# Raw rows at the head of a two-layer kernel's first stream, and another order of turns and rows in its last feed-forward

### What is the reference?

```python
# first layer, first step: root mean square norm with gain g_mix, then a projection of 7,536 columns
h = x * rsqrt(mean(x * x, -1) + 1e-6) * g_mix
proj = h @ w_in
...
# second layer, last step
h = rms_norm_2(x, mlp_norm_pre[l]) * (1.0 + sc2) + sh2
y = jnp.square(jax.nn.relu(h @ w_up[l])) @ w_down[l]
x = x + g2 * rms_norm_2(y, mlp_norm_post[l])
```

### Which lines change?

In the first stream, x is turned raw, five groups of four transposes ahead of the products and three between the first chunks; gain and parts are taken straight from the accumulators, and the norm's factor is multiplied in when a block leaves them. The squares follow the second chunk, and the parameter block goes. In the feed-forward, the turn of `he` stands after two of the four `up` chunks of the next step, with `up` alternating between two pairs of banks; the last turn stands ahead of the last `down`. The two constant rows are loaded in the last iteration of the ring, and all of the closing row is made before the last four additions.

```diff
-    def rest(self, sp, src, iters, body, split, slots=RING, beside=lambda i, j: None):
+    def rest(self, sp, src, iters, body, split, slots=RING, beside=lambda i, j: None, at_last=lambda: None):
...
+        at_last()
...
+class RawRows:
+    BANKS = 5
...
+    def src(self, k):
+        return self.chip.psum[:, 2 + k // 2 % self.BANKS, k % 2 * S:(k % 2 + 1) * S]
+
+    def sync(self, sp):
+        src = self.chip.dram["x"][0].rearrange("(t p) n -> t p n", p=P)
+        for t in range(T):
+            sp.dma_start(self.x[:, t], src[t]).then_inc(self.x_in[t], 16)
+
+    def pool(self, po):
+        self.chip.nc.gpsimd.memset(self.zero, 0.0).then_inc(self.cleared, 1)
+
+    def load(self, sc):
+        d = self.chip.dram
+        sc.dma_start(self.chip.const[:], d["consts"][:, 0:MAIN]).then_inc(self.loaded, 16)
+        for name, (at, n) in CC.items():
+            src = d[name]
+            if name == "conv_b_2" or len(src.shape) == 2:
+                src = src.rearrange("a (r p) -> (a r) p", p=P)
+            sc.dma_start(self.rows[at:at + n, :], src).then_inc(self.gain_in if name == "g_mix" else self.rows_in, 16)
+        sc.wait_ge(self.loaded, 16)
+        self.chip.warm_root()
+
+    def tensor(self, pe):
+        nc, ident = self.chip.nc, self.chip.c("ident")
+        pe.wait_ge(self.loaded, 16)
+        pe.wait_ge(self.gain_in, 16)
+        nc.tensor.transpose(self.par[:, 0:self.early], self.rows[0:self.early, :],
+                            ident[0:self.early, 0:self.early]).then_inc(self.turned, 1)
+        for t in range(T):
+            pe.wait_ge(self.x_in[t], 16)
+        self.turns(pe, 0, self.BANKS)
+
+    def turns(self, pe, first, end):
+        nc, ident = self.chip.nc, self.chip.c("ident")
+        for g in range(first, end):
+            if g >= self.BANKS:
+                pe.wait_ge(self.split.act_lo, (g - self.BANKS) // 2 + 1)
+            turn(nc, pe, self.chip.psum[:, 2 + g % self.BANKS], ident,
+                 [self.x[:, t, k * P:(k + 1) * P] for k in (2 * g, 2 * g + 1) for t in range(T)], self.x_turned)
+            if g == self.BANKS - 1:
+                pe.wait_ge(self.rows_in, 16 * (len(CC) - 1))
+                pe.wait_ge(self.copied, 1)
+                nc.tensor.transpose(self.par, self.rows[0:NPAR, :], ident[0:NPAR, 0:NPAR]).then_inc(self.turned, 1)
+
+    def part_hi(self, sc, q):
+        if q == 0:
+            sc.wait_ge(self.copied, 1)
+        for k in range(q * KC, (q + 1) * KC):
+            if k % 2 == 0:
+                sc.wait_ge(self.x_turned, k // 2 + 1)
+            ins = self.chip.nc.scalar.activation(self.split.a[0][:, k], self.src(k), ACT.Identity,
+                                                 scale=self.gain[:, k:k + 1])
+            if k % 2 == 1:
+                ins.then_inc(self.split.act_hi, 1)
+
+    def part_lo(self, ve, q):
+        for k in range(q * KC, (q + 1) * KC):
+            if k % 2 == 0:
+                ve.wait_ge(self.split.act_hi, k // 2 + 1)
+            ins = self.chip.nc.vector.scalar_tensor_tensor(self.split.a[1][:, k], self.src(k), self.gain[:, k:k + 1],
+                                                           self.split.a[0][:, k].bitcast(F32), ALU.mult, ALU.subtract)
+        ins.then_inc(self.split.act_lo, 1)
+
+    def gains(self, ve):
+        ve.wait_ge(self.turned, 1)
+        self.chip.nc.vector.tensor_copy(self.chip.cols[:, 0:self.early], self.par[:, 0:self.early]).then_inc(self.copied, 1)
+
+    def columns(self, ve):
+        ve.wait_ge(self.turned, 2)
+        self.chip.nc.vector.tensor_copy(self.chip.cols[:, self.early:NPAR], self.par[:, self.early:]).then_inc(self.copied, 1)
+
+    def square(self, sc):
+        for t in range(T):
+            self.chip.nc.scalar.activation(self.squares[:, t], self.x[:, t], ACT.Square,
+                                           accum_out=self.sums[:, t]).then_inc(self.summed, 1)
+
+    def root(self):
+        root(self.chip.nc, self.mean[:], self.rs[:], self.asked, self.rooted)
+
+    def factors(self, ve):
+        nc, step = self.chip.nc, Steps(ve, self.dve)
+        ve.wait_ge(self.summed, T)
+        step(nc.vector.tensor_reduce(self.mean[:], self.sums, AX.X, ALU.add))
+        step(nc.vector.tensor_scalar(self.mean[:], self.mean[:], 1.0 / D, 1e-6, ALU.mult, ALU.add))
+        inverse_root(nc, step, self.mean[:], self.rs[:], self.tmp[:], self.asked, self.rooted)
+        ve.sem_inc(self.factored, 1)
...
-def load_parameters(chip, x, y, sums, zero, first_weights):
...
+    up_bank = lambda e: (e + 1) % per * T
...
-                sp.wait_ge(split.act_lo, KT // KC)
-                sp.dma_start(bias, row(d["b_ada_2"][:, at_row])).then_inc(rows_in, 16)
-                sp.dma_start(weight[:], row(d[post])).then_inc(rows_in, 16)
-                ring.rest(sp, weights, SLICES // per, body, split, FEW, beside)
+                def rows_late():
+                    sp.wait_ge(split.act_lo, KT // KC)
+                    sp.dma_start(bias, row(d["b_ada_2"][:, at_row])).then_inc(rows_in, 16)
+                    sp.dma_start(weight[:], row(d[post])).then_inc(rows_in, 16)
+
+                ring.rest(sp, weights, SLICES // per, body, split, FEW, beside, rows_late)
...
-                def up(i, j0):
-                    for j in range(n_up):
-                        split.use(pe, j0 + j, i, lambda t, j=j: bank[:, 2 * (j // KC) + t], split.parts,
-                                  j % KC * KC, j % KC == 0, j % KC == KC - 1)
+                def up(i, e, j0, first, end):
+                    for j in range(first, end):
+                        split.use(pe, j0 + j, i, lambda t: bank[:, up_bank(e) + t], split.parts,
+                                  j * KC, j == 0, j == n_up - 1)
...
                 def step(i, e):
-                    up(i, base(e))
+                    up(i, e, base(e), 0, n_up // 2)
+                    pe.wait_ge(added, at(i, e, 4, 1))
+                    turn_he(i, e - 1)
+                    up(i, e, base(e), n_up // 2, n_up)
                     down(i, e, base(e) + n_up)
-                    pe.wait_ge(added, at(i, e, 4, 4))
-                    turn_he(i, e)
 
                 split.begin_tensor(pe)
                 norm.tensor(pe)
-                up(0, 0)
-                turn_he(0, -1)
+                up(0, -1, 0, 0, n_up)
                 steps(pe, step)
+                pe.wait_ge(added, at(rounds, left, 4, 0))
+                turn_he(rounds, left - 1)
...
-                    nc.scalar.activation(act_[:], bank[:, 0:2], ACT.Relu).then_inc(act_done, 1)
+                    nc.scalar.activation(act_[:], bank[:, up_bank(e):up_bank(e) + T], ACT.Relu).then_inc(act_done, 1)
...
                 def step(i, e):
+                    hi(i, base(e), 2, 4)
                     turned_hi(i, e)
-                    hi(i, base(e), 2, 6)
+                    hi(i, base(e), 4, 6)
                     f(i, e, base(e) + 3)
                     hi(i, base(e), 6, one + 2)
...
                 def step(i, e):
+                    lo(i, base(e), 2, 4)
                     turned_lo(i, e)
-                    lo(i, base(e), 2, n_up + 2)
+                    lo(i, base(e), 4, n_up + 2)
                     f(i, e)
...
                 ve.wait_ge(row_made, 1)
                 for b in range(4):
-                    cols = slice(b * NB, (b + 1) * NB)
-                    if b < 2:
-                        lo(rounds, base(left), 2 + b, 3 + b)
                     at_b = slice(b * NB, (b + 1) * NB)
                     vstep(nc.vector.tensor_tensor(gate[:, at_b], bank[:, b], bias[:, at_b], ALU.add))
                     vstep(nc.vector.tensor_tensor(gate[:, at_b], gate[:, at_b], weight[:, at_b], ALU.mult))
-                    add(rounds, left, b, base(left) + b)
+                for b in range(4):
+                    if b < 2:
+                        lo(rounds, base(left), 2 + b, 3 + b)
                     if b:
                         done = slice((b - 1) * NB, b * NB)
                         ve.wait_ge(squared, T * b)
                         vstep(nc.vector.tensor_tensor(out[:, :, done], out[:, :, done], over(gate[:, done], 1, T), ALU.mult))
+                    add(rounds, left, b, base(left) + b)
...
-        norm = Normed(chip, st, tiles(pool[:, 0:T * D]), tiles(pool[:, T * D:]), sums, actT, gain)
+        raw = RawRows(chip, st, tiles(pool[:, 0:T * D]), tiles(pool[:, T * D:]), sums, qkT[0:1, 0:RW_COLS], split, gain)
...
+                raw.sync(sp)
+                ring.first(sp, weights, FEW, 0, split.view)
+                sp.wait_ge(raw.cleared, 1)
                 sp.dma_start(d["proj1"][0:1, DSA_COLS:IN1], qkT[0:1, 0:RW_COLS]).then_inc(zeroed, 16)
-                ring.first(sp, weights, FEW, 3, split.view)
...
+                for slot in range(RING):
+                    pe.sem_inc(ring.free[slot], 1)
                 split.begin_tensor(pe)
-                norm.tensor(pe)
+                raw.tensor(pe)
...
+                        if j == 0:
```

(68 more changed lines are left out.)

### What does the profiler show before the change?

How to read it: one execution, slowest core, us unless ns; L and a number is a source line. 1 busy time by engine, 2 the same in 40 slices (tenths; PEclk the granted TensorE clock), 3 DMA queues, 4 the chain that set the end, 5 groups by cost and what they waited for, 6 DMA issues and landing times. The chain is left out here.

```text
span 3158.3 us, 43182 instructions
## 1 busy us (share of the span) xinstructions
PE 2984.1 (94%) x17312; PEld 2439.1 (77%) x17312; DVE 2155.4 (68%) x2427; ACT 1508.6 (48%) x1829; POOL 260.4 (8%) x134
## 2 busy tenths in 40 slices
PE   7998968998899999998999999999997999999997
PEld 7888956966776678776788878878786888888886
DVE  6779847365899977776458868745666566656666
ACT  4345522243677755554344475555344444444443
POOL 0000002000000000000000000000003333233320
PEclk9999978999999999998999999999998999999999
DMA  7888867087999977772677754664765566666653
GB/s 259 294 266 269 273 230 280 17 333 283 349 374 353 372 258 268 264 259 88 203 225 216 234 165 155 223 223 147 273 227 187 197 215 213 215 205 217 213 200 107
DMA packets 362745, 737.98 MB, mean 234 GB/s; under 512 B 20469, under 2 KB 118882, under 8 KB 353231
## 3 DMA queue, kind: packets, MB, share of 16 engines
q1 hardware_dynamic: 347348, 710.58, 65.8%
q10 hardware_dynamic: 15228, 25.05, 2.2%
HBM read 708.93 MB, written 26.65 MB: 233 GB/s over the span
## 5 line engine op out<-in xcount | busy, mean ns | idle before, releaser
L300 DVE TENSOR_TENSOR moe_w_lo<-ring,moe_w_hi 128x1024 fp32r<-128x1024 f32 x384 | 457.6, 1220 | 132.4 <-ACT moe_w_hi L290 127.7
L300 DVE TENSOR_TENSOR mx_w_lo<-ring,mx_w_hi 128x1024 fp32r<-128x1024 f32 (+1 forms) x288 | 346.7, 1209 | 278.7 <-ACT mx_w_hi L290 275.3
L290 ACT CAST moe_w_hi<-ring 128x1024 fp32r<-128x1024 f32 x384 | 395.4, 1048 | 246.8 <-PE psum L316 242.4
L300 DVE TENSOR_TENSOR mlp_w_lo<-ring,mlp_w_hi 128x1024 fp32r<-128x1024 f32 x256 | 324.9, 1271 | 272.4 <-ACT mlp_w_hi L290 271.4
L290 ACT CAST mx_w_hi<-ring 128x1024 fp32r<-128x1024 f32 (+1 forms) x288 | 296.7, 1036 | 421.2 <-PE psum L316 403.6
L290 ACT CAST mlp_w_hi<-ring 128x1024 fp32r<-128x1024 f32 x256 | 268.3, 1050 | 407.8 <-PE psum L316 400.8
L316 PE MATMUL psum<-mx_w_hi,mx_a_hi 128*128 128x496 f32 (+1 forms) x1024 | 406.5, 397 | 5.2 <-DVE mx_w_lo L300 3.7
L316 PE MATMUL psum<-mx_w_lo,mx_a_hi 128*128 128x496 f32 (+1 forms) x1024 | 398.7, 389 | 0.0
L316 PE MATMUL psum<-mx_w_hi,mx_a_lo 128*128 128x496 f32 (+1 forms) x1024 | 398.5, 389 | 0.0
L316 PE MATMUL psum<-in_w_hi,in_a_hi 128*128 128x314 f32 x768 | 243.9, 318 | 17.1 <-DVE in_w_lo L300 16.9
L316 PEld LDWEIGHTS psum<-mx_w_hi,mx_a_hi 128*128 128x128 f32 x1024 | 193.6, 189 | 57.5 <-issue 12.5
(11 more groups left out here) (615 smaller groups left out, 5738.7 us busy)
## 6 DMA issues: line engine op xcount, KB each, us to landing
ring<-in_w_ada SPq DMA_DIRECT2D x64, 1024.0 KB, 9.3
ring<-in_w_e_gate SPq DMA_DIRECT2D x64, 1024.0 KB, 6.7
ring<-in_w_e_up SPq DMA_DIRECT2D x64, 1024.0 KB, 7.1
ring<-in_w_e_down SPq DMA_DIRECT2D x64, 1024.0 KB, 6.3
ring<-in_w_up SPq DMA_DIRECT2D x64, 1024.0 KB, 5.2
ring<-in_w_down SPq DMA_DIRECT2D x64, 1024.0 KB, 5.1
ring<-in_w_in SPq DMA_DIRECT2D x64, 992.0 KB, 5.5
ring<-in_w_in SPq DMA_DIRECT2D x96, 628.0 KB, 6.4
```

What stands on the lines that cost most here:

```text
L290: self.nc.scalar.copy(self.w[0][:, self._half(j, half), :, 0:cols], self.view[:, slot, ks, 0:cols]).then_inc(self.hi_done, 1)
L300: self.nc.vector.tensor_tensor(self.w[1][:, q, :, 0:cols], self.view[:, j % self.slots, ks, 0:cols], self.w[0][:, q, :, 0:cols].bitcast(F3 ...
```

### What were the times without the change?

| what | value |
|---|---|
| median of 3 runs | 3159.49 us (3158.61 to 3163.03) |
| profiled execution | 3160.18 us, span 3158.3 us |
| TensorE busy | 2984.1 us, 94% |
| VectorE, ScalarE, GpSimd busy | 2155.4, 1508.6, 260.4 us |
| granted TensorE clock, 0 to 25 and 36 to 60 us | 1.00, 1.00 |
| granted TensorE clock, 2400 to 2450 us | 0.77 |
| TensorE busy, 25 to 36 us | 9.85 of 11.00 us |
| TensorE busy, 60 to 120 us; DMA share there | 55.62 of 60.00 us; 0.89 |
| TensorE waits for the first stream's weight remainders, 0 to 420 us | 16.9 us in 16 waits |

### Did it help?

The kernel now needs 0.61% less time.

The changed kernel took 3142.09 us (median of 4 runs, 3141.48 to 3145.29) where the kernel before took 3161.26 us (4 runs, 3158.61 to 3163.18). The ratio is 0.9939, 95% interval 0.9925 to 0.9952: 0.6% faster, by 19 us where 14 were forecast. The profiled executions have spans of 3140.0 and 3158.3 us.

A forecast was written before the change was run, and what follows sets the result against it. The prediction took TensorE to bound both changed stages wherever its operands are there, leaving its waits at each head and VectorE's work behind its last product: 3159.5 - 5 - 8.3 - 0.7 = 3145.5 us, range 3141 to 3153.

The forecast's parts named there:

- The first product near 14 us: First stream's head: raw turns need only x, in by 9.27 us; an estimated 4.7 us later products start, instead of 20.68 us.
- About 5 us net in the head: First stream's head: earlier products, less 2.4 us for three late groups between chunks, plus some 1 us of stalls gone.
- Kept to the end of the stage: First stream: the lead of about 5 us is kept because the weight transfers start earlier too.
- 8.3 us in the feed-forward: Feed-forward's start: chunks loaded earlier let the next `up` follow at once, saving 5.75 + 1.10 + 1.41 us.
- Nothing in the later steps: Feed-forward's later steps: the turn already follows without a gap, so moving it gives nothing.
- The rival: Feed-forward: the turn amid `up` delays weight parts, about 2 us in each of 15 steps, ending at 3175 us; slower 0.03.
- 0.7 us at the end: Kernel's end: eight products of 0.69 us move ahead, but additions wait for squares between; about 0.7 us remains.

### Why the forecast of faster was right, and its size too small

The main cause of the gain is TensorE waiting less in two places. In the head it gained 6.9 us by the second block; in the feed-forward it no longer idles 5.75 us ahead of the first turned slice, and the turn and the step behind it run at full pace, 8.27 us in all. The parts stand apart: the new head alone took 3154.49 us and the new turn alone 3153.09 us against 3163.02 us of the kernel before, 8.5 and 9.9 us; loading the constant rows late and nothing else left the time where it was (ratio 0.9997, 0.9984 to 1.0010).

**The first product near 14 us.** Right: 13.81 us. Raw turns started when x was there, at 9.22 us instead of 14.17. Holding them until the factor was made put the first product at 17.82 us and the second block 3.97 us back. So of the 6.91 us won by the second block, 4.0 are the early turn and 2.9 the rest of the new head: no scaling of x, fewer turns ahead of the products (with all of them there, 1.41 us went), and parts taken straight from the accumulators. What the last is worth by itself no run shows. The way to 13.81 was in part luck: the forecast added up one group of turns, its parts and the first weight chunk, 4.7 us, but TensorE itself was turning all five groups until the first product, twenty transposes at 0.21 us from 9.22 to 13.5 us and then the parameter rows. The parts were there at about the same time: with the turns held back, the product waited 0.18 us for a weight remainder.

**About 5 us net in the head, since three late groups cost 12 x 0.2 = 2.4 us and 1 us of stalls goes.** This step failed, in its size. The 0.2 us per transpose was read from a stretch ahead of the products, where transposes run at half their later pace. Both paces stand within one set of 32, in the trace of the kernel whose only change was the late load of the constant rows and whose head is that of before (us, busy and count of TensorE and of its weight loads for these transposes alone, granted clock, DMA share, GB/s):

```profile
15.00:17.00 2.00, 2.00 (x11) 2.00 (x10) 1.00 0.25 81
17.00:19.00 2.00, 2.00 (x20) 2.00 (x19) 1.00 0.00 0
```

They start 0.21 us apart up to 17.0 us and 0.11 from 17.2 on. In the trace before, the same change of pace comes at 19.8 us, 3.3 us after VectorE had scaled the last rows (16.49), so the scaling does not set it. Nor does the view's 1.00 speak against the clock: the trace's first clock record begins at 17.13 us here and at 19.88 us before, where the pace changes, and earlier stretches are printed as 1.00 for want of a record. That 0.21 us is the price at the lower clock, 1.2 GHz, is therefore inferred from the pace, which doubles there, and not recorded.

Between products a group of four takes 0.35 us to the next product, or 1.05 us for three, and some 1.3 us with the slower second product behind each. The first four chunks took 15.35 us after (13.81 to 29.16) and 15.38 us before (20.68 to 36.06), against 13.88 us for four undisturbed chunks (36.06 to 49.94 in the trace before): the late groups and their side effects cost 1.47 us and the old stalls had cost 1.50, so the net is nothing and the whole 6.9 us stayed. Those stalls were put at 1 us and were 1.5; the late groups were put at 2.4 and were at most 1.47. With all turns ahead of the first product it came 2.8 us later (eight more transposes at 0.21 us, a wait of 0.57 for a bank, four at the faster pace), and half of that, 1.41 us, was left at the second block.

**Kept to the end of the stage.** The lead was kept, and in this pair of traces grew to 9.0 us at the last block. That growth of 2.1 us lies where products wait for weights, as two such waits in the trace before and after show (with the idle in brackets).

```profile
113.92 0.41 PE L316 MATMUL psum<-in_w_hi,in_a_hi 128*128 128x314 f32 x1 [2.70 <-DVE in_w_lo L300]
```
```profile
105.52 0.41 PE L317 MATMUL psum<-in_w_hi,in_a_hi 128*128 128x314 f32 x1 [1.51 <-DVE in_w_lo L301]
```

In the 10 us that follow the longer one, TensorE was granted 0.83 of its clock before; from 115 to 125 us it had all of it after, though the kernel after had 0.50 from 136.8 to 140.2 us. No run ties this growth to the change: from the second block to the last, three traces with the old head took 371.57, 373.62 and 373.63 us and four with the new one 371.53, 372.56, 373.19 and 375.08. It is taken as scatter.

**8.3 us in the feed-forward, from 5.75 of idle, 1.10 of a slow turn and 1.41 of a slow first step.** Right: 8.27 us. But its reason, that chunks loaded earlier let the next `up` follow, named the smaller part. The new turn with the old loads left only a wait of 0.52 us and made the stage 9.0 us shorter, 7.4 if 1.6 us are taken off for the first `up`, which began at the lower clock in the trace before and happened not to in this one. The earlier loads with the old turn left 4.84 of the 5.75 us of idle and made the stage 3.3 us shorter, 1.7 with the same taken off. The old order made the next `up` wait behind the turn, and the turn behind relu and square, whether its chunk was there or not.

The clock's part is seen in the stretches (us, busy and count of each engine, granted clock, DMA share, GB/s), first of before and then of after, where the same work runs without the idle (the products of the first `up` begin at 2406.37 us):

```profile
2440.00:2445.00 5.00, 0.00 (x0) 0.00 (x0) 4.69 (x5) 1.67 (x2) 0.00 (x0) 0.83 1.07 393
2445.00:2450.00 5.00, 4.74 (x15) 4.08 (x16) 1.49 (x3) 1.07 (x2) 0.54 (x1) 0.50 1.01 396
2450.00:2460.00 10.00, 10.00 (x45) 8.30 (x44) 4.83 (x3) 3.56 (x4) 9.55 (x6) 0.99 0.15 37
```
```profile
2406.00:2410.00 4.00, 3.63 (x9) 2.85 (x10) 4.00 (x6) 1.07 (x4) 3.92 (x2) 0.58 0.67 234
2410.00:2430.00 20.00, 20.00 (x89) 16.53 (x89) 16.91 (x15) 9.25 (x9) 9.03 (x5) 1.00 0.57 180
2430.00:2445.00 15.00, 15.00 (x72) 12.52 (x71) 9.67 (x9) 7.56 (x9) 9.76 (x6) 1.00 0.73 256
```

Before, TensorE had 0.50 of its clock, 1.2 of 2.4 GHz, in the 5 us behind the idle. After, it began the first `up` at 0.58, much as before (0.57 from 2416 to 2420 us), soon after a 13.9 us wait for the norm that both kernels have, and it kept 1.00 from 2410 us through the turn. The Trainium skill, "TensorE: Matmul & The Clock Gate", Part 1, says that the throttled state is the default and that activity releases it; these rows agree.

**Nothing in the later steps.** Right: a step with its turn takes 43.54 + 0.87 us in both traces. The rival, that the turn amid `up` delays weight parts in each of 15 steps, did not come: no later step is longer.

**0.7 us at the end.** Right in kind, 0.56 us measured, and every trace with the old end took 39.58 to 39.63 us behind the start of the last `down`, every one with the new end 39.02 or 39.03. Six of the eight gate products of 0.69 us had stood behind TensorE's last product (the other two ran beside it); they are gone, 4.1 us. But the new order makes each product with the gate wait for the squares of the block just added, 1.41 and 1.40 us in two rounds, and the last sum wait 0.59 us for the last squares.

The sum 5 + 8.3 + 0.7 = 14 us became 9.47 + 8.27 + 0.56 = 18.3 us in the traces. Of the 9.47, 6.9 are the head's by the runs; 2.1 arose behind its second block and 0.5 in stages that no run changed. So the runs tie some 15.7 us to the change, at the lower end of what the interval of the ratio allows (15 to 24 us), and the rest of the measured 19 is scatter as far as is known.

### What carries over to other kernels?

A scale per row can be multiplied in when the product leaves its accumulator, so that transposes and products start when the raw rows land. When a small operation of TensorE waits for a chain through other engines, put the next independent products ahead of it: the gain is the idle and the slow clock behind it. A unit price belongs to the stretch it was read in: a transpose among products cost half of one in the first microseconds of the launch, where the profile has no record of the clock.

### What did the runs show that was not expected?

Code that no run changed scattered more than most of the terms here: from the last block's eviction in the first stream to the start of the feed-forward, the seven traces (one for each kernel) took 1973.3 to 1981.6 us. Differences of a few microseconds were therefore read from marks inside one stage, not from the ends.

For the launch's first microseconds the view prints a granted clock that the trace does not record. After the change the five groups of transposes at the head took 4.50 us for 20, 0.21 us from one start to the next, and the groups between products 0.11; the view gives 1.00 for both stretches, but the trace's first clock record begins at 13.88 us, beside the first product at 13.81. The value of 1.00 that the view printed for 0 to 25 us of the kernel before is likewise a record only from 19.88 us on.
